# Latent-attention query tiles: a copy on ScalarE ahead of VectorE's two multiplies, and a statistic that waits for ScalarE alone

## The chip, the cores and the metric

The kernel runs on one NeuronCore of a Trainium2 chip. Its time is device microseconds of that core, from the first to the last of the program. The engines are TensorE (PE, with its weight loads PEld), VectorE (DVE), ScalarE (ACT), GpSimd (POOL) and SyncE (SP), which only issues transfers. Each has its own program, run in order; semaphores tie the programs together. Lower is better.

## The reference

A two-layer transformer block on 16 meta tokens and 512 tokens (T = 528 columns here, D = 1024). Each layer has a mixer of three attention branches (a forgetting one, a latent one called MLA, a sliding-window one), gated and merged, and a gated feed-forward with a short convolution. The change lies in the queries of the latent branch:

```python
q = (rms_norm(cq, mla_q_a_g) @ mla_w_q_up).reshape(B, L, MLA_HEADS, MLA_NOPE_DIM + MLA_ROPE_DIM)
q = rms_norm(q, mla_q_g)
q = jnp.concatenate([q[..., :MLA_NOPE_DIM], rope(q[..., MLA_NOPE_DIM:], pos)], axis=-1)
...
def rms_norm(x, g):
    y = xf * lax.rsqrt(jnp.mean(xf * xf, axis=-1, keepdims=True) + EPS)
    return (y * g.astype(jnp.float32)).astype(x.dtype)
```

So for each of 8 heads in each of 2 layers, a tile of 96 rows (64 plain, 32 turned by position) is squared for its mean square, multiplied by its gains, turned and scaled by the inverse root.

## The kernel before, in words

Everything is held transposed: features on partitions, the 528 tokens along the row. Float32 products are made of three passes over a high and a low part (`xh`, `xl` for activations, `wh`, `wl` for weights). Weights come in chunks of 8 blocks (128x1024). SP loads `raw`, DVE casts it to `wh` (L1707), POOL subtracts to `wl` in four instructions of 128x256 (L844), two chunks ahead of PE.

The mixer's projections are tiles of 128x528 in PSUM, in an order written by hand (`ORDER`); two slots of PSUM take turns, so a tile's products can start when the tile two before it has been taken from its slot. A planner (`mixer_plan`) lays a fixed order of steps for each engine against the row of weight blocks, with leads and lags in blocks; nothing is decided at run time. Tiles are named by kind: `mq` are the 8 query tiles of the latent branch (96 rows, and 32 more that hold the position rows swapped), `mk` its keys, `mv` its values, `g` and `y` gates and branch products. In each layer the query tiles come in the order mq1, mq0, mq2, mq3, mq4, mq5, mq6, mq7, spread over about 155 us.

What happens to an `mq` tile before the change:

- "done" on ACT (L1101): the square of rows 0 to 95, from PSUM to `sq`. On DVE: the multiply of the swapped rows 96 to 127 by the gain-and-angle table `gq` (L1867), then of rows 0 to 95 (L1869), both from PSUM into two of the three `rawt` buffers. The first waits for the tile and for the earlier holders of these buffers (`raw_taken`), the second also for ACT's square, so that the two engines are not on the same bank at once.
- "stat" on PE (L1412): the sum of squares over the rows, by a product with ones, written over the tile in its own PSUM slot. So it waits for the square (`squared`) and for DVE's second multiply (`query_turned`).
- Then ACT copies the sum out (`ssum`, L1043), which frees the slot, and makes a first inverse root in three steps (L1060 to L1062); DVE adds the swapped part ("turn", L1912), improves the root ("newton", L1725, L1728) and scales the tile ("norm", L1940); ACT and POOL split the result into high and low parts (L1043, L1015).

Other tiles that are normed (`mk`, for instance) are copied to `rawt` by ACT and then squared. Between these steps DVE also takes the running maxima of attention scores (step "M", L2000; "MM", L1978), adds masks (L2024), scales head outputs (L2036, L2041), and takes branch products out of PSUM (L1876, L1881). PE transposes the maxima of a job in step "NT" (L1544 to L1546), after the last of them. Gate, value and product tiles share the PSUM slots with the `mq` tiles.

Of the kernel before, what the change touches and what calls it, by code (L numbers as in the profile page):

```python
# [6 lines left out]
ALU = mybir.AluOpType  # L7
ACT = mybir.ActivationFunctionType

P = 128  # L10
# [9 lines left out]
HD = 64  # L20
ROPE = 32
MQ = HD + ROPE
# [388 lines left out]
def build(nc, W, H, PRM, CST, POS, OUT, SCR, counts):  # L411
# [47 lines left out]
    gq = sb("gq", [P, T])  # L459
# [12 lines left out]
    rawt = sb("rawt", [P, 3, T])  # L472
    sq = sb("sq", [P, 2, T])
# [40 lines left out]
    def full(slot):  # L514
        return ps[slot][:, CENTRE:CENTRE + T]
# [26 lines left out]
    tile_ready = S("tile_ready")  # L542
# [204 lines left out]
    with block as blk:  # L747
# [292 lines left out]
        def _(act):  # L1040

            def copy(out, in_):
                return nc.scalar.activation(out, in_, ACT.Copy)  # L1043
# [42 lines left out]
            for l in range(DEPTH):  # L1086
                for s in plan["act"]:
# [6 lines left out]
                    elif s[0] == "done":  # L1094
                        t = s[1]
                        if t.kind in NORMED:
                            act.wait_ge(tile_ready.sem, tile_ready.at(l, t.i))
                            if t.n >= 2:
                                act.wait_ge(stat_ready.sem, stat_ready.at(l, "sq", t.n - 2))
                            if t.kind == "mq":  # L1100
                                nc.scalar.activation(sq[0:MQ, t.n % 2, :], full(t.slot)[0:MQ, :],  # L1101
                                                     ACT.Square).then_inc(squared.sem, squared.tick((l, t.i)))
                            else:
                                for before in raw_before[t.i]:
                                    act.wait_ge(raw_taken.sem, raw_taken.at(l, before))
                                copy(rawt[:, t.raw, :], full(t.slot)).then_inc(copied.sem, copied.tick((l, t.i)))
                                nc.scalar.activation(sq[:, t.n % 2, :], full(t.slot),
                                                     ACT.Square).then_inc(squared.sem, squared.tick((l, t.i)))
                        elif t.kind == "ff":
                            act.wait_ge(tile_ready.sem, tile_ready.at(l, t.i))  # L1110
                            if l > 0:
                                act.wait_ge(heads_low.sem, heads_low.at(l - 1, len(JOBS) - 1))
                            copy(oraw[0:HEADS, 0:T], full(t.slot)[0:HEADS, :]).then_inc(
                                logit_taken.sem, logit_taken.tick((l,)))
                            copy(krt[HD:P, :], full(t.slot)[HD:P, :]).then_inc(
                                rope_copied.sem, rope_copied.tick((l,)))
                        elif t.kind == "mv":
                            act.wait_ge(tile_ready.sem, tile_ready.at(l, t.i))
                            n = value_sets.index(f"{t.kind}{t.m}")
                            if n > 0:  # L1120
                                act.wait_ge(values_tail.sem, values_tail.at(l, n - 1))
                            copy(vt[:, 1:T + 1], full(t.slot)).then_inc(
                                values_copied.sem, values_copied.tick((l, t.kind, t.m)))
# [254 lines left out]
        def _(pe):  # L1378
# [40 lines left out]
            for l in range(DEPTH):  # L1419
# [5 lines left out]
                for s in plan["pe"]:  # L1425
# [35 lines left out]
                    elif s[0] == "stat":  # L1461
                        t = s[1]
                        pe.wait_ge(squared.sem, squared.at(l, t.i))
                        if t.kind == "mq":
                            pe.wait_ge(query_turned.sem, query_turned.at(l, t.i))
                        if t.kind == "cq":
                            pe.wait_ge(squares_joined.sem, squares_joined.at(l))
                            ins = stat(t.slot, sq[:, t.n % 2, :], ones)
# [230 lines left out]
        def _(dve):  # L1699
# [104 lines left out]
            for l in range(DEPTH):  # L1804
                n_blocks = 0
                for s in plan["dve"]:
# [30 lines left out]
                    elif s[0] == "done":  # L1837
# [11 lines left out]
                        elif t.kind == "g":  # L1849
                            dve.wait_ge(tile_ready.sem, tile_ready.at(l, t.i))  # L1850
                            if t.m[0] == MLA and t.m[1] in G_STORED_IN_H:
                                dve.wait_ge(scores_ready.sem, scores_ready.at(l, len(JOBS) - 2, 1, KT - 1))
                            elif t.m[0] != FOX:
                                before = gate_before(t.m)
                                if before is None:
                                    dve.wait_ge(key_filled.sem, key_filled.at(l, FIRST_JOB[SWA] + 1))
                                else:
                                    dve.wait_ge(gate_used.sem, gate_used.at(l, "sum", *before))
                            nc.vector.scalar_tensor_tensor(
                                out=gate_tile(t.m), in0=src, scalar=-0.5 / D, in1=lrstd[:, :],  # L1860
                                op0=ALU.mult, op1=ALU.mult).then_inc(gate_taken.sem, gate_taken.tick((l,) + t.m))
                        elif t.kind == "mq":
                            dve.wait_ge(tile_ready.sem, tile_ready.at(l, t.i))
                            main, turned = rawt[:, t.raw, :], rawt[:, (t.raw + 1) % 3, :]
                            for before in raw_before[t.i]:
                                dve.wait_ge(raw_taken.sem, raw_taken.at(l, before))
                            nc.vector.tensor_tensor(turned[HD:MQ, :], src[MQ:P, :], gq[MQ:P, :], ALU.mult)  # L1867
                            dve.wait_ge(squared.sem, squared.at(l, t.i))
                            nc.vector.tensor_tensor(main[0:MQ, :], src[0:MQ, :], gq[0:MQ, :], ALU.mult).then_inc(  # L1869
                                query_turned.sem, query_turned.tick((l, t.i)))  # L1870
                        elif t.kind == "y":
                            br, d = t.m
                            gate = gate_tile(t.m)
                            dve.wait_ge(tile_ready.sem, tile_ready.at(l, t.i))
                            dve.wait_ge(gate_ready.sem, gate_ready.at(l, br, d))
                            nc.vector.scalar_tensor_tensor(out=gate, in0=gate, scalar=1.0, in1=src, op0=ALU.add,  # L1876
                                                           op1=ALU.mult).then_inc(
                                gate_used.sem, gate_used.tick((l, br, d)))
                            dve.wait_ge(gate_used.sem, gate_used.at(l, br, d))
                            if br != FOX:  # L1880
                                nc.vector.tensor_tensor(merged[:, d, :], merged[:, d, :], gate, ALU.add).then_inc(  # L1881
                                    gate_used.sem, gate_used.tick((l, "sum", br, d)))
                                dve.wait_ge(gate_used.sem, gate_used.at(l, "sum", br, d))
                            if br == MLA and d != Y_LAST[0]:
                                low_of_merged(l, Y_LAST[Y_LAST.index(d) - 1])
# [342 lines left out]
```

## Time and profile before

| what | value |
|---|---|
| time, median of 3 runs | 1951.73 us (1951.27 to 1952.45) |
| the profiled execution: its time, its span | 1950.57 us, 1948.7 us |
| busy, share of span | PE 97%, DVE 59%, POOL 53%, ACT 39% |
| granted TensorE clock, mean | 0.996 of full |
| chain that ended last | PE 82%, DVE 9%, POOL 4%, ACT 3% |

How to read the rows further down. A row of the timeline is: start in us, duration in us, engine, line, operation, out<-in by the program's names, shapes, xcount, and in brackets the idle time ahead of it on its engine and what ended that. A row of the waits is: who waited, for whom: us in total, times, longest us. A row of a tile's view is: line, engine, operation, count, shortest/median/longest ns, first and last start, shapes. A row of the stretches is: from:to, length, busy us (instructions) of PE, PEld, DVE, ACT, POOL, then the granted TensorE clock as a share of full speed (1.00 is 2.4 GHz, 0.5 is 1.2 GHz), then the DMA share and GB/s.

### The profile page before, as it was taken

How to read it: one execution, taken by the hardware profiler on the slowest of the kernel's cores; microseconds unless marked ns; L12 is line 12 of the kernel's file. 1: busy time of each engine (PE TensorE's matmuls, PEld its weight loads, DVE VectorE, ACT ScalarE, POOL GpSimd, SP SyncE). 2: the span in 40 equal slices, each digit the busy share in tenths (PEclk: the TensorE clock that was granted, in tenths of full speed). 3: DMA queues.
4: the chain of work that ended last, by engine and by line, in shares of the span. 5: the costliest groups of instructions: out<-in, count | busy, mean ns of one | idle time of the engine just before them, and what ended most of it. 6: DMA issues, size and time to landing. Idle time of an engine off the chain costs nothing.

```text
span 1948.7 us, 36280 instructions
## 1 busy us (share of the span) xinstructions
PE 1890.2 (97%) x14300; PEld 1799.0 (92%) x14300; DVE 1158.1 (59%) x2121; ACT 758.7 (39%) x1506; POOL 1024.3 (53%) x1310
## 2 busy tenths in 40 slices
PE   7899999999999999999998999999999999999999
PEld 7889998898999999999997899988989999999887
DVE  7666477887465556552246665778884656656411
ACT  5557656664323222210035566566643232222100
POOL 7756555444454444454567465554444544554553
PEclk9999999999999999999999999999999999999999
DMA  4211111111232222223232121121112323223322
GB/s 153 77 49 62 56 66 55 55 55 55 74 128 83 94 91 91 94 89 96 87 116 66 56 66 55 59 63 55 55 55 76 132 87 98 87 93 94 102 92 98
DMA packets 45090, 156.61 MB, mean 80 GB/s; under 512 B 5044, under 2 KB 5300, under 8 KB 44920
## 3 DMA queue, kind: packets, MB, share of 16 engines
q1 hardware_dynamic: 44776, 154.06, 24.6%
q8 instruction: 114, 1.87, 0.4%
q14 instruction: 56, 0.46, 0.1%
q10 hardware_dynamic: 144, 0.22, 0.0%
HBM read 149.94 MB, written 4.26 MB: 79 GB/s over the span
## 4 chain that ended last, share of the span: by engine, by line
PE 82%; DVE 9%; POOL 4%; ACT 3%; issue 2%; DMA 0%; DVEq 0%; ACTq 0%; POOLq 0%
PE ps L1393 21%; PE ps L1396 21%; PE ps L1398 21%; PE ps L1625 5%; PE ps L1412 2%; PE ps L1408 2%; PE ps L1404 2%; PE ps L1407 2%; POOL wl L844 2%; PE ps L1577 2%; DVE osum L2036 1%; PE ps L1536 1%; DVE ps L2000 1%; DVE wh L1707 1%; PE ps L1583 1%
## 5 line engine op out<-in xcount | busy, mean ns | idle before, releaser
L844 POOL TENSOR_TENSOR wl<-raw,wh 128x256 fp32r<-128x256 f32 x1076 | 789.9, 765 | 723.3 <-DVE wh L1707 715.3
L1393 PE MATMUL ps<-xh,wh 128*128 128x264 f32 (+1 forms) x2880 | 809.0, 302 | 19.6 <-DVE wl L1787 9.3
L1396 PE MATMUL ps<-xl,wh 128*128 128x264 f32 (+1 forms) x2880 | 762.6, 285 | 0.0
L1398 PE MATMUL ps<-xh,wl 128*128 128x264 f32 (+1 forms) x2880 | 583.2, 284 | 0.0
L1393 PEld LDWEIGHTS ps<-xh,wh 128*128 128x128 f32 x2880 | 545.5, 189 | 40.0 <-issue 26.2
L1396 PEld LDWEIGHTS ps<-xl,wh 128*128 128x128 f32 x2880 | 545.9, 190 | 18.2 <-issue 10.1
L1398 PEld LDWEIGHTS ps<-xh,wl 128*128 128x128 f32 x2880 | 450.2, 190 | 0.0
L1707 DVE CAST wh<-raw 128x1024 fp32r<-128x1024 f32 x270 | 206.1, 764 | 177.5 <-PE ps L1393 86.9
L2024 DVE TENSOR_TENSOR ps<-ps,cst 128x112 f32<-128x112 f32 (+1 forms) x192 | 67.3, 352 | 124.1 <-PE ps L1583 79.1
L1625 PE MATMUL ps<-pt,vx 128*128 128x512 f32 (+5 forms) x384 | 138.8, 443 | 2.1 <-ACT pt L1305 1.1
L1360 ACT ACTIVATE cv<-ps,prm 128x528 f32<-128x528 f32 (+1 forms) x44 | 34.6, 786 | 209.0 <-DVE ps L2082 209.0
L2082 DVE TENSOR_TENSOR ps<-ps,rstd 128x528 f32<-128x528 f32 (+1 forms) x88 | 62.1, 705 | 80.5 <-PE ps L1398 80.4
L1393 PE MATMUL ps<-oth,wh 128*128 128x264 f32 (+1 forms) x384 | 107.2, 301 | 0.4 <-DVE ssum L1834 0.2
L1307 ACT ACTIVATE pt<-ps 128x256 f32<-128x256 f32 (+4 forms) x176 | 71.8, 420 | 90.7 <-DVE ps L2024 89.7
L1396 PE MATMUL ps<-otl,wh 128*128 128x264 f32 (+1 forms) x384 | 101.2, 284 | 0.0
L1396 PE MATMUL ps<-al,wh 128*128 128x264 f32 x352 | 93.0, 285 | 0.0
L1393 PE MATMUL ps<-ah,wh 128*128 128x264 f32 x352 | 92.9, 284 | 0.0
L2036 DVE RECIPROCAL osum<-osum 128x132 f32<-128x132 f32 x96 | 89.9, 959 | 1.0
L1398 PE MATMUL ps<-oth,wl 128*128 128x264 f32 (+1 forms) x384 | 77.5, 283 | 0.0
L1536 PE MATMUL ps<-xk,xq 96*128 96x400 f32 (+13 forms) x256 | 70.4, 296 | 7.2 <-DVE nmx L2000 5.9
L1393 PEld LDWEIGHTS ps<-oth,wh 128*128 128x128 f32 x384 | 72.6, 189 | 2.9 <-DVE ssum L1834 0.7
L1396 PEld LDWEIGHTS ps<-otl,wh 128*128 128x128 f32 x384 | 72.6, 189 | 1.1 <-issue 0.5
(198 smaller groups left out, 3385.8 us busy)
## 6 DMA issues: line engine op xcount, KB each, us to landing
raw<-weights SPq DMA_DIRECT2D x270, 512.0 KB, 3.5
h<-tokens SPq DMA_DIRECT2D x4, 528.0 KB, 6.7
h<-tokens SPq DMA_DIRECT2D x8, 264.0 KB, 5.4
residual<-h SPq DMA_DIRECT2D x8, 264.0 KB, 5.0
h<-residual SPq DMA_DIRECT2D x8, 264.0 KB, 5.7
out<-h SPq DMA_DIRECT2D x8, 256.0 KB, 4.5
cst<-constants SPq DMA_DIRECT2D x1, 820.0 KB
gsb<-constants SPq DMA_DIRECT2D x2, 264.0 KB, 7.2
```

The lines of the kernel that those rows point to most:

```text
L844: ins = nc.gpsimd.tensor_tensor(wl[c % SPLIT][:, part], raw[:, c % RAW, part], wh[c % SPLIT][:, part].bitcast(F32), ALU.subtract)
L1307: ins = nc.scalar.activation(pt[0:nk, i, 0:nq], bank[0:nk, 0:nq], ACT.Exp)
L1393: a = nc.tensor.matmul(out, a_hi, x_hi[:, sl], start=first, stop=False)
L1396: nc.tensor.matmul(out, a_hi, x_lo[:, sl], start=False, stop=False)
L1398: ins = nc.tensor.matmul(out, a_lo, x_hi[:, sl], start=False, stop=last)
L1404: a = nc.tensor.matmul(out, a_hi, x_hi, start=first, stop=False)
L1536: ins = nc.tensor.matmul(bank[:, col:col + nk], xq[rows, i, e, q], xk[rows, i, e, k0:k0 + nk], start=True, stop=True)
L1625: ins = nc.tensor.matmul(heads_out[:, c:c + nq], vals, pt[:, i, 0:nq], start=t == 0, stop=t == KT - 1)
L1707: nc.vector.tensor_copy(wh[c % SPLIT][:, :], raw[:, c % RAW, :]).then_inc(s_hi, 1)
L2024: nc.vector.tensor_tensor(sc, sc, cst[0:nk, a:a + n], ALU.add).then_inc(scores_masked.sem, scores_masked.tick((l, j, e, t)))
L2036: nc.vector.reciprocal(osum[:, a:a + T // 4], osum[:, a:a + T // 4]).then_inc(dve_step.sem, dve_step.tick((l, "recip", j, q)))
L2082: nc.vector.tensor_tensor(src[:, skip:T], src[:, skip:T], rstd[:, skip:T], ALU.mult).then_inc(up_scaled.sem, up_scaled.tick((l, t)))
```

## The change

For `mq` tiles, ACT now copies the whole tile to `rawt` first and then squares it, as it does for other kinds; DVE's two multiplies read that copy in `rawt` and write `rawt` (the second in place); the statistic on PE waits for the square alone. ACT's copy takes over DVE's wait for the earlier holders of the `rawt` buffers.

```diff
@@ ScalarE, "done" @@
-                            if t.kind == "mq":
-                                nc.scalar.activation(sq[0:MQ, t.n % 2, :], full(t.slot)[0:MQ, :],
-                                                     ACT.Square).then_inc(squared.sem, squared.tick((l, t.i)))
-                            else:
-                                for before in raw_before[t.i]:
-                                    act.wait_ge(raw_taken.sem, raw_taken.at(l, before))
-                                copy(rawt[:, t.raw, :], full(t.slot)).then_inc(copied.sem, copied.tick((l, t.i)))
-                                nc.scalar.activation(sq[:, t.n % 2, :], full(t.slot),
-                                                     ACT.Square).then_inc(squared.sem, squared.tick((l, t.i)))
+                            for before in raw_before[t.i]:
+                                act.wait_ge(raw_taken.sem, raw_taken.at(l, before))
+                            copy(rawt[:, t.raw, :], full(t.slot)).then_inc(copied.sem, copied.tick((l, t.i)))
+                            rows = slice(0, MQ) if t.kind == "mq" else slice(0, P)
+                            nc.scalar.activation(sq[rows, t.n % 2, :], full(t.slot)[rows, :],
+                                                 ACT.Square).then_inc(squared.sem, squared.tick((l, t.i)))
@@ TensorE, "stat" @@
                         pe.wait_ge(squared.sem, squared.at(l, t.i))
-                        if t.kind == "mq":
-                            pe.wait_ge(query_turned.sem, query_turned.at(l, t.i))
@@ VectorE, "done" @@
                         elif t.kind == "mq":
-                            dve.wait_ge(tile_ready.sem, tile_ready.at(l, t.i))
                             main, turned = rawt[:, t.raw, :], rawt[:, (t.raw + 1) % 3, :]
                             for before in raw_before[t.i]:
                                 dve.wait_ge(raw_taken.sem, raw_taken.at(l, before))
-                            nc.vector.tensor_tensor(turned[HD:MQ, :], src[MQ:P, :], gq[MQ:P, :], ALU.mult)
-                            dve.wait_ge(squared.sem, squared.at(l, t.i))
-                            nc.vector.tensor_tensor(main[0:MQ, :], src[0:MQ, :], gq[0:MQ, :], ALU.mult).then_inc(
+                            dve.wait_ge(copied.sem, copied.at(l, t.i))
+                            nc.vector.tensor_tensor(turned[HD:MQ, :], main[MQ:P, :], gq[MQ:P, :], ALU.mult)
+                            nc.vector.tensor_tensor(main[0:MQ, :], main[0:MQ, :], gq[0:MQ, :], ALU.mult).then_inc(
                                 query_turned.sem, query_turned.tick((l, t.i)))
```

On ScalarE, at tile mq0 of the first layer (the square, with the copies of the values `vx` and of the query `xq` behind it), the program before reads:

```order
L1101 ACTIVATE sq<-ps 96x528 [waits statistic_ready,tile_ready]
L1043 ACTIVATE vx<-ps 17x64 [waits product_done,key_rows_zeroed,values_transposed]
L1043 ACTIVATE vx<-ps 128x4x64
L1043 ACTIVATE vx<-ps 17x64
L1043 ACTIVATE vx<-ps 128x4x64
L1043 ACTIVATE vx<-ps 17x64 [waits product_done,key_rows_zeroed,values_tail_transposed]
L1043 ACTIVATE vx<-ps 17x64
L1043 ACTIVATE xq<-q_87 96x528 [waits tile_scaled_down,scores_ready]
L1043 ACTIVATE ssum<-ps 128x528 [waits statistic_ready,tile_scaled_down]
```

and the changed one:

```order
L1043 ACTIVATE rawt<-ps 128x528 [waits tile_scaled_down,statistic_ready,tile_ready]
L1104 ACTIVATE sq<-ps 96x528
L1043 ACTIVATE vx<-ps 17x64 [waits product_done,key_rows_zeroed,values_transposed]
L1043 ACTIVATE vx<-ps 128x4x64
L1043 ACTIVATE vx<-ps 17x64
L1043 ACTIVATE vx<-ps 128x4x64
L1043 ACTIVATE vx<-ps 17x64 [waits product_done,key_rows_zeroed,values_tail_transposed]
L1043 ACTIVATE vx<-ps 17x64
L1043 ACTIVATE xq<-q_87 96x528 [waits tile_scaled_down,scores_ready]
L1043 ACTIVATE ssum<-ps 128x528 [waits statistic_ready,tile_scaled_down]
```

The copy stands ahead of the square and brings the wait `tile_scaled_down` (which is `raw_taken`, DVE's norm of an earlier tile) with it, ahead of the value copies; nothing else moved.

On VectorE, at tile mq1 of the first layer (the two multiplies, two maxima behind them, then the head sums, and at the end the branch product L1876 whose slot PE wants), the program before reads:

```order
L1867 TENSOR_TENSOR rawt<-ps,gq 32x528 [waits tile_scaled_down,tile_ready]
L1869 TENSOR_TENSOR rawt<-ps,gq 96x528 [waits tile_squared]
L2000 ISA ps,nm_99<-ps,cst,nsink 128x144 [waits scores_for_max]
L2000 ISA nm_99 128x1
L2000 ISA ps,nmx<-ps,cst,nsink 128x272 [waits scores_for_max]
L2000 ISA nmx 128x1
L2032 TENSOR_TENSOR osum<-osum 128x18 [waits meta_heads_copied,heads_copied]
L2032 TENSOR_TENSOR oraw<-oraw 128x18
L2036 RECIPROCAL osum<-osum 128x132 [waits dve_step]
L1912 TENSOR_TENSOR rawt<-rawt 32x528 [waits query_turned]
L2036 RECIPROCAL osum<-osum 128x132
L1876 SCALAR_TENSOR_TENSOR merged<-merged,ps 128x528 [waits gate_ready,tile_ready]
```

and the changed one, whose later lines are the same but for line numbers:

```order
L1862 TENSOR_TENSOR rawt<-rawt,gq 32x528 [waits tile_copied,tile_scaled_down]
L1863 TENSOR_TENSOR rawt<-rawt,gq 96x528
L1994 ISA ps,nm_99<-ps,cst,nsink 128x144 [waits scores_for_max]
L1994 ISA nm_99 128x1
L1994 ISA ps,nmx<-ps,cst,nsink 128x272 [waits scores_for_max]
```

The place in the order is the same; the first multiply waits for ACT's copy in place of the tile, the second waits for nothing more, and both take `rawt` and not `ps` as their first input.

## Rows read from the trace of the kernel before

**Rows 1.** Stretches: the latent branch of layer 0.

```profile
305.00:460.00 155.00, 148.90 (x1081) 137.58 (x1080) 130.14 (x263) 94.99 (x198) 72.81 (x84) 0.99 0.17 55
```

**Rows 2.** Waits of the whole span: DVE's masks for scores, PE's statistic.

```profile
DVE ps L2024 <- PE ps L1580: 43.7, 39, 4.8
...
PE ps L1412 <- DVE rawt L1869: 8.3, 8, 2.0
```

**Rows 3.** Tile view of rawt: ACT's copies, DVE's first multiply, the add.

```profile
L1043 ACT ACTIVATE rawt<-ps x40: 590/610/614, 23.7 to 1427.8; 128x528 f32<-128x528 f32 x40
...
L1867 DVE TENSOR_TENSOR rawt<-ps,gq x16: 711/712/714, 312.0 to 1422.4; 32x528 f32<-32x528 f32 x16
...
L1912 DVE TENSOR_TENSOR rawt<-rawt x16: 700/982/1584, 315.9 to 1424.8; 32x528 f32<-32x528 f32 x16
```

**Rows 4.** Timeline: DVE and POOL on SBUF at once, at two places.

```profile
326.56 1.32 POOL L1015 TENSOR_TENSOR yq<-q,xq 96x528 fp32r<-96x528 f32 x1
326.85 1.58 DVE L1912 TENSOR_TENSOR rawt<-rawt 32x528 f32<-32x528 f32 x1
...
466.31 3.31 POOL L1024 TENSOR_TENSOR yk<-q,xk 96x528 fp32r<-96x528 f32 x2 [4.89 <-ACT xk L1043]
466.93 1.50 DVE L1707 CAST wh<-raw 128x1024 fp32r<-128x1024 f32 x1
```

**Rows 5.** Timeline around tile mq1, layer 0.

```profile
311.83 2.81 POOL L844 TENSOR_TENSOR wl<-raw,wh 128x256 fp32r<-128x256 f32 x4 [8.04 <-DVE wh L1707]
312.00 0.71 DVE L1867 TENSOR_TENSOR rawt<-ps,gq 32x528 f32<-32x528 f32 x1
312.19 0.60 ACT L1101 ACTIVATE sq<-ps 96x528 f32<-96x528 f32 x1
...
318.30 0.39 PE L1393 MATMUL ps<-lath,wh 128*128 128x264 f32 x1 [0.44 <-DVE merged L1876]
```

**Rows 6.** Timeline around tile mq0, layer 0.

```profile
322.25 0.70 DVE L1940 TENSOR_TENSOR q<-rawt,rstd 96x528 f32<-96x528 f32 x1
...
325.17 1.13 PE L1412 MATMUL ps<-sq,cst 96*128 96x264 f32 x4 [1.33 <-DVE rawt L1869]
```

**Rows 7.** Around tile mq2, layer 0: timeline rows, and a stretch.

```profile
350.66 2.86 POOL L1024 TENSOR_TENSOR yk<-q,xk 96x528 fp32r<-96x528 f32 x2 [7.44 <-ACT xk L1043]
...
352.38 0.71 DVE L1867 TENSOR_TENSOR rawt<-ps,gq 32x528 f32<-32x528 f32 x1
...
364.84 0.39 PE L1536 MATMUL ps<-xk,xq 96*128 96x264 f32 x1 [1.01 <-DVE nmx L2000]
352.30:364.80 12.50, 11.36 (x88) 10.81 (x86) 12.29 (x23) 6.97 (x15) 6.95 (x8) 1.00 0.16 43
```

**Rows 8.** Timeline behind tiles mq3 and mq5, layer 0.

```profile
372.46 0.70 DVE L1876 SCALAR_TENSOR_TENSOR gsb<-gsb,ps 128x528 f32<-128x528 f32 x1 [0.69 <-PE ps L1398]
...
411.94 0.25 DVE L1978 CUSTOM_DVE_ANT_0 ps<-ps,cst 16x16 f32<-16x16 f32 x1
...
412.35 0.28 PE L1544 MATMUL ps<-cst,nm 128*128 128x128 f32 x1
```

**Rows 9.** Behind mq7 in layers 0 and 1: timeline rows and stretches.

```profile
449.02 1.13 PE L1412 MATMUL ps<-sq,cst 96*128 96x264 f32 x4 [1.97 <-DVE rawt L1869]
...
454.71 0.27 PE L1544 MATMUL ps<-cst,nm 128*128 128x128 f32 x1
...
1423.97 1.13 PE L1412 MATMUL ps<-sq,cst 96*128 96x264 f32 x4 [2.02 <-DVE rawt L1869]
...
1427.75 0.21 DVE L1978 CUSTOM_DVE_ANT_0 ps<-ps,cst 16x16 f32<-16x16 f32 x1
...
1428.27 0.27 PE L1544 MATMUL ps<-cst,nm 128*128 128x128 f32 x1
450.00:454.00 4.00, 4.00 (x23) 3.98 (x22) 2.62 (x5) 3.63 (x6) 0.27 (x1) 0.57 0.43 135
1425.00:1429.00 4.00, 4.00 (x35) 3.82 (x34) 3.83 (x11) 3.68 (x7) 0.22 (x1) 1.00 0.38 131
```

## The prediction

> **What bounds the kernel now.** I began with the stretches of the latent branch, the only place that the change touches [rows 1]. Over its 155 us PE is busy 148.90 us and DVE 130.14: PE sets the pace, but DVE is close behind, and where DVE has a backlog PE waits for it. The view of waits then gives what the change aims at: PE's statistic waited 8.3 us in total for DVE's multiply, at 8 of the 16 tiles [rows 2]. That is the most which removing this wait can return directly. It is 0.43% of the span, and about 0.2% is what a measurement of this kernel can tell from no change.
>
> Third, the timeline at each tile, asking which wait of PE follows and what DVE does meanwhile. Behind mq2, DVE is busy 12.29 of 12.50 us, up to the maxima for which PE waits 1.01 us at 364.84 [rows 7]: every delay of DVE in this stretch arrives at PE in full. Behind mq5 the last maximum ends at 412.19 and PE's transpose of the maxima starts at 412.35 [rows 8]; behind mq7 of layer 1 it is 427.96 and 428.27 after the thousand [rows 9]. There PE does not show a wait, because it has just lost the same time at the statistic. So the statistic's wait stands in front of a second one, for the same late engine.
>
> **The change, part by part.** 16 tiles, 8 in each layer.
>
> *ACT's copy.* 16 more copies of 128x528 at 610 ns [rows 3], about 9.8 us of ACT, which is busy 94.99 us of 155 [rows 1]: hidden, except where something behind it is late. The statistic then needs copy and square, some 1.2 us after ACT gets to the tile; where PE did not wait before, I cost this at nothing, since three weight blocks lie between a tile's end and its statistic.
>
> *DVE's multiplies.* The same number, but their first input moves from PSUM to SBUF. Alone they would last as long as before: the add, with the same 32x528 and both inputs in SBUF, has a minimum of 700 ns against 712 for the multiply from PSUM [rows 3]. By the Trainium skill (VectorE: DVE Perf Modes, the TRN2 errata) an instruction from SBUF is charged 58 fixed cycles and one from PSUM 120, so 62 cycles, an estimated 65 ns for each, 2 us over the 32; the two rows show 12 ns, and I go by them.
>
> The spread matters more than the minimum. The first multiply, from PSUM, keeps within 3 ns over 16 tiles. The add, all in SBUF, goes from 700 to 1584 [rows 3]. The timeline shows why: POOL's subtraction holds from 326.56 to 327.88, the add starts at 326.85 and ends at 328.43, that is 0.55 us after POOL [rows 4]. So an instruction of DVE with both inputs in SBUF stands still until the running one of POOL ends, and then takes its 0.55. POOL waits too: its two subtractions at 466.31 take 3.31 us where 1.32 each would do, with DVE's cast between them [rows 4]; they take turns. Both multiplies move into this class, and POOL is busy 72.81 of the 155 us [rows 1]. The Trainium skill (SBUF — State Buffer, Who interferes with whom) lets a DVE instruction with two SBUF inputs and a GpSimd instruction that reads SBUF exclude each other in full, whichever issues first; it speaks against this change, and by it the sum would be the one below.
>
> Tile by tile, layer 0 (layer 1 repeats it):
>
> - **mq1.** ACT gets to the tile at 312.19 [rows 5], so the copy is done at 312.80 and DVE starts 0.8 us later than its 312.00. POOL runs four subtractions of 0.70 from 311.83. The first multiply waits for the second of these (to 313.23) and ends at 313.8, the second for the third (to 314.4) and ends at 314.95. It would have ended at 313.52, so DVE is 1.4 us later, with some 0.15 of slack behind. The branch product L1876 stands in this queue, and PE already waits 0.44 us for it at 318.30: **1.3 us lost**. Without blocking 0.6; up to 2.3 if DVE's head sums then meet POOL's next instruction.
> - **mq0.** Here the copy must wait for the norm of mq1, which ends at 322.95, as the `rawt` buffers are shared. Copy and square then end at 324.1 and the statistic starts at about 324.2 instead of 325.17 [rows 6]. Of the 1.33 us of wait, **0.9 us is gained**; as little as 0.4 if DVE's delay passes on through the heads' copy.
> - **mq2.** POOL's second subtraction of the pair at 350.66 ends at 353.52, the multiply starts at 352.38 [rows 7]: 1.1 us of standing still, then POOL's weight subtraction takes a turn ahead of the second one, together 1.5. All of it arrives at PE's wait at 364.84, which already was a wait for DVE: **1.45 us lost**, 0 without blocking. The 0.2 us returned at this tile's statistic is given back there.
> - **mq3.** The first multiply waits for the copy and both for POOL, 1.55 us together. DVE has 0.69 us idle behind it [rows 8] and a little more before the transpose: **0.6 us lost**, between 0 and 1.1.
> - **mq4, mq6.** DVE becomes about 1.1 us later, but what follows are masks for which it waits for PE's scores, 43.7 us over 39 of them, 1.1 each [rows 2]; that takes it up: nothing. Without this cover it would be 1.1 us each.
> - **mq5.** PE no longer waits at the statistic (about 0.5 us) and reaches the transpose sooner, but the last maximum comes no sooner, it comes later: 0.5 at the multiplies, more if the branch sum then meets POOL's head subtraction. **0.8 us lost**, between 0 and 1.25.
> - **mq7.** PE's wait of 1.97 us at 449.02 goes, and comes back at the transpose, as does the 2.02 of layer 1. In layer 0 TensorE's clock fell in this place: granted 0.57 of full speed from 450 to 454 (1.2 GHz most of the time) where the same stretch of layer 1 had 1.00 [rows 9]. From the statistic to the transpose that makes 454.71 - 449.02 = 5.69 us against 1428.27 - 1423.97 = 4.30, so 1.4 us. Without the fall and with DVE 0.6 later through POOL, layer 0 **gains 1.0**; layer 1, whose maxima end at 1427.96 and whose transpose starts at 1428.27, **loses 0.4**.
>
> Sum of layer 0: 1.3 - 0.9 + 1.45 + 0.6 + 0.8 - 1.0 = 2.25 lost. Layer 1: the same with +0.4 in place of -1.0, 3.65. Together 5.9 us.
>
> *The clock.* Longer single waits of PE come with this: 1.0 + 1.45 at 364.84 and about 2.1 at the transpose behind mq7, in both layers; four of over 2 us. Of the two waits of this size that are shown, at mq7, one was followed by a fall and one was not. I take two falls of 1.4 us, 2.8; none and four are the bounds (0 to 5.6). That is 8.7 us on the profiled execution's 1950.57, or 1959.3. Its time stands 1.2 under the median of the three runs, so against these I say **1960 us**.
>
> **The rivals.**
>
> *The statistic was the real wait* (chance 0.14): DVE would have room behind it, and POOL would stand in the way only seldom. For it speaks that all eight waits name DVE's multiply and nothing else, and that at mq4 and mq6 DVE does go idle. Against it stands the filled stretch behind mq2. It would give back 8.3 and the fall of 1.4: 1942. It decides if DVE's total delay at a tile stays under 0.3 us.
>
> *A wait is only moved* (0.24): no blocking to speak of, PE waits at the transpose instead of the statistic, and mq0's gain pays for mq1's late start. The bounds without blocking give 0.6 - 0.9 at each mq1 and mq0, 0 at mq2, mq3 and mq5, and for mq7 the 1.4 or nothing: between 1949 and 1953. It is what a change to a second wait for the same engine does when it costs that engine nothing.
>
> *Blocking*, the forecast (0.62 in all): 1953 to 1968, by the bounds above: the upper end of each term in both layers is 4.6 - 0.8 + 3 + 2.2 + 2.5, mq7 -0.6, and 5.6 for the clock, 16.5. Its own range is 1954 to 1967.
>
> **How the numbers follow.** The likeliest case gives 1960. The upper end, 1967, leaves out 0.04 of the blocking case; the lower, 1949, leaves out the first rival. Slower by over 0.2% means above 1955.6: nearly all of the blocking case, 0.58. Within 0.2%: the moved wait and the lower end of blocking, 0.28. Faster: 0.14.
>
> **What would show it.** In the changed profile the two multiplies should have medians near 1.1 us and a spread from 0.70 to over 1.5, and the weight subtractions on POOL should be longer at these places. The statistic's waits should be gone but at mq0, where ScalarE ends it after 0.4 us. New or longer waits of PE should stand at the branch product behind mq1 (1.7 us), at the maximum behind mq2 (2.5), and at the transposes behind mq3, mq5 and mq7 (0.6, 1.3, 2). ACT's busy time should rise by 9 to 10 us with nothing waiting for it. I am wrong if the multiplies stay near 0.7 us, or if the transposes show no wait: then the backlog of DVE did not reach PE. The least certain are the meetings of DVE and POOL: a shift of 0.1 us in either decides whether an instruction stands still for 0.7 us, and a loss early in the layer shifts none of the later meetings only so long as DVE, POOL and PE shift together.

## The result and the profile after

The changed kernel takes 1961.95 us (median of 4 runs, 1960.63 to 1962.49) against 1951.5 for the kernel before: a ratio of 1.0052, with a 95% interval of 1.004 to 1.0064. It is slower by about 10.4 us. Run again on another occasion it took 1961.67, a ratio of 1.0056 (1.0043 to 1.0068).

The stretch of the latent branch in layer 0, and behind it a stretch of layer 1 just behind tile mq1, in the changed kernel; the columns are those of [rows 1]:

```profile
305.00:460.00 155.00, 145.76 (x1043) 133.25 (x1042) 133.62 (x262) 95.54 (x197) 77.98 (x80) 0.99 0.18 55
1298.00:1308.00 10.00, 9.22 (x42) 7.76 (x42) 9.57 (x16) 4.50 (x12) 2.47 (x4) 0.66 0.14 50
```

Against [rows 1], PE is busy 3.1 us less in the same 155 us, DVE 3.5 and POOL 5.2 more. Over the whole span POOL's busy time rises by 16.2 us and DVE's by 8.5, though neither got work; ACT's, which got 16 copies, by 7.9.

Where PE waits now, from the view of waits, and the tile's own instructions:

```profile
PE ps L1390 <- DVE gsb L1870: 7.6, 6, 2.3
PE ps L1531 <- DVE nmx L1994: 7.2, 6, 2.1
...
PE ps L1539 <- DVE nm L1972: 2.0, 4, 0.7
...
PE ps L1390 <- POOL latl L1007: 1.6, 2, 0.8
PE ps L1531 <- DVE nma L1994: 1.4, 2, 0.8
```

```profile
L1862 DVE TENSOR_TENSOR rawt<-rawt,gq x16: 702/922/1722, 313.4 to 1434.0; 32x528 f32<-32x528 f32 x16
L1863 DVE TENSOR_TENSOR rawt<-rawt,gq x16: 705/1144/1153, 314.3 to 1434.7; 96x528 f32<-96x528 f32 x16
```

The statistic's 8.3 us of wait for DVE [rows 2] are gone, all of them. In their place stand waits for the gate products L1870, for the maxima (nmx was 5.9 us over 4 before, nma had none), for the last maximum (nm was 0.5) and for POOL's low part of the latent row. The two multiplies, 711 to 714 ns before [rows 3] (the second 703 to 705), now spread to 1.7 us. Summed over all 32 they take 34.6 us in place of 22.7.

Tile mq1 of layer 0, rows of the timeline:

```profile
312.26 3.74 POOL L844 TENSOR_TENSOR wl<-raw,wh 128x256 fp32r<-128x256 f32 x4 [8.02 <-DVE wh L1702]
...
313.36 0.89 DVE L1862 TENSOR_TENSOR rawt<-rawt,gq 32x528 f32<-32x528 f32 x1 [0.96 <-ACT rawt L1043]
...
314.27 1.15 DVE L1863 TENSOR_TENSOR rawt<-rawt,gq 96x528 f32<-96x528 f32 x1
...
316.14 1.35 POOL L1007 TENSOR_TENSOR latl<-q,lath 128x528 fp32r<-128x528 f32 x1
...
317.64 0.36 PE L1390 MATMUL ps<-lath,wh 128*128 128x264 f32 x1 [0.78 <-POOL latl L1007]
```

DVE sits idle 0.96 us for the copy, then DVE and POOL take turns: POOL's four subtractions take 3.74 us in place of 2.81 [rows 5], the subtraction behind them comes late, and PE waits for that one. At 319.68 PE waits another 0.43 us, for the branch product, about as long as before (0.44).

Tile mq2 of layer 0, and the waits of PE behind it:

```profile
351.78 2.85 POOL L1024 TENSOR_TENSOR yk<-q,xk 96x528 fp32r<-96x528 f32 x2 [7.43 <-ACT xk L1043]
...
353.48 1.71 DVE L1862 TENSOR_TENSOR rawt<-rawt,gq 32x528 f32<-32x528 f32 x1
...
355.21 1.14 DVE L1863 TENSOR_TENSOR rawt<-rawt,gq 96x528 f32<-96x528 f32 x1
...
361.94 0.39 PE L1531 MATMUL ps<-xk,xq 96*128 96x272 f32 x1 [0.60 <-DVE nma L1994]
...
364.46 0.33 PE L1531 MATMUL ps<-xk,xq 96*128 96x144 f32 x1 [0.67 <-DVE nmx L1994]
...
367.38 0.39 PE L1531 MATMUL ps<-xk,xq 96*128 96x264 f32 x1 [1.07 <-DVE nmx L1994]
```

POOL's subtraction ends at 354.63 and the multiply 0.56 us later. The 1.4 us that both multiplies lose come out at three maxima behind them, where one wait of 1.01 stood [rows 7].

Tiles mq3, mq5 and mq7, layer 0, then mq7 of layer 1, the waits of PE and what the statistic does:

```profile
376.77 0.39 PE L1390 MATMUL ps<-xh,wh 128*128 128x264 f32 x1 [0.78 <-DVE gsb L1870]
...
414.23 0.39 PE L1390 MATMUL ps<-xh,wh 128*128 128x264 f32 x1 [0.56 <-DVE gsb L1870]
...
416.79 0.33 PE L1539 MATMUL ps<-cst,nm 128*128 128x128 f32 x1 [0.71 <-DVE nm L1972]
...
451.44 1.05 PE L1409 MATMUL ps<-sq,cst 96*128 96x264 f32 x4
...
456.50 0.39 PE L1390 MATMUL ps<-xh,wh 128*128 128x264 f32 x1 [2.25 <-DVE gsb L1870]
...
1438.51 0.38 PE L1390 MATMUL ps<-xh,wh 128*128 128x250 f32 x1 [2.30 <-DVE gsb L1870]
```

At mq7 the statistic starts at once, and 5 us later PE stands still for 2.25 us, where it had stood 1.97 at the statistic [rows 9]: the same late engine, one step further on.

### The profile page after: what moved, and what is told of

It reads as the page before. It is cut to its first block, busy times and chain, and to the rows that moved or that the text cites. A ratio compares the mean times of both kernels' runs of the same rounds, so it can differ in the third digit from the quotient of the medians.

```text
span 1960.7 us, 36296 instructions
## 1 busy us (share of the span) xinstructions
PE 1897.6 (97%) x14300; PEld 1804.3 (92%) x14300; DVE 1166.6 (59%) x2121; ACT 766.6 (39%) x1522; POOL 1040.5 (53%) x1310
## 4 chain that ended last, share of the span: by engine, by line
PE 82%; DVE 8%; POOL 4%; ACT 3%; issue 2%; DMA 0%; DVEq 0%; ACTq 0%; POOLq 0%
PE ps L1390 21%; PE ps L1393 21%; PE ps L1395 21%; PE ps L1620 5%; PE ps L1405 2%; PE ps L1401 2%; PE ps L1404 2%; PE ps L1409 2%; POOL wl L844 2%; PE ps L1572 2%; PE ps L1531 1%; DVE osum L2030 1%; PE ps L1578 1%; DVE wh L1702 1%; DVE ps L1994 1%
## 5 line engine op out<-in xcount | busy, mean ns | idle before, releaser
L844 POOL TENSOR_TENSOR wl<-raw,wh 128x256 fp32r<-128x256 f32 x1076 | 807.1, 782 | 720.4 <-DVE wh L1702 712.4
```

Of the source, the lines that this page charges most:

```text
L844: ins = nc.gpsimd.tensor_tensor(wl[c % SPLIT][:, part], raw[:, c % RAW, part], wh[c % SPLIT][:, part].bitcast(F32), ALU.subtract)
```

## The experiments

All were timed against the kernel before. e1 to e3 take the change apart: first ScalarE's copy, then VectorE's late start, then the operand, and last (from e3 to the changed kernel) the removed wait.

**e1, the copy alone.** To the kernel before:

```diff
-                            if t.kind == "mq":
-                                nc.scalar.activation(sq[0:MQ, ...
...
+                            for before in raw_before[t.i]:
+                                act.wait_ge(raw_taken.sem, ...
+                            rows = slice(0, MQ) if t.kind == "mq" else slice(0, P)
+                            copy(rawt[rows, t.raw, :], full(t.slot)[rows, :]).then_inc(copied.sem, ...)
+                            nc.scalar.activation(sq[rows, ...
```

> The kernel before, with ScalarE's copy of rows 0 to 95 of each query tile to rawt put ahead of the square; VectorE still multiplies from PSUM and TensorE still waits for both. This is the price of the copy alone. Blocking (VectorE's SBUF multiplies and GpSimd take turns) says that the copy is nearly free: 0.4 us lost at each mq1, because the second multiply waits for a square that comes 0.5 us later, nothing elsewhere, so 1950 to 1953.5 and within 0.2% of the kernel before. If instead ScalarE's 9.8 us of extra work are what costs (its late squares, late copies of lath, late sums), then most of the changed kernel's 10.5 us appears here: 1957 or more.

Measured 1957.78 us, 1.0032 (1.002 to 1.0045): a miss. The first row is a head sum at mq1 of layer 0 in the kernel before; then follow the timeline of e1 there and, from its view of stretches, the 8 us behind it:

```profile
314.58 0.18 DVE L2032 TENSOR_TENSOR osum<-osum 128x18 f32<-128x18 f32 x1
```

```profile
313.44 0.70 DVE L1866 TENSOR_TENSOR rawt<-ps,gq 96x528 f32<-96x528 f32 x1 [0.61 <-ACT sq L1104]
...
314.90 1.31 POOL L1007 TENSOR_TENSOR latl<-q,lath 128x528 fp32r<-128x528 f32 x1
...
315.19 1.06 DVE L2029 TENSOR_TENSOR osum<-osum 128x18 f32<-128x18 f32 x1 [0.28 <-ACT oraw L1043]
...
319.71 0.59 PE L1390 MATMUL ps<-lath,wh 128*128 128x264 f32 x1 [1.75 <-DVE merged L1873]
```

```profile
318.00:326.00 8.00, 6.29 (x24) 5.38 (x25) 7.82 (x15) 2.66 (x6) 0.96 (x2) 0.59 0.00 1
```

The second multiply waits 0.61 us for the square. That small delay puts the head sum of 128x18, which takes 0.18 before, beside POOL's subtraction, where it takes 1.06, and the branch product is late: PE waits 1.75 us for it, in place of 0.44. Behind this wait the granted clock is 0.59 (for the most part 1.2 GHz, half of full speed); the kernel before has 1.00 in the same stretch. The same happens in layer 1, and there the clock also falls behind mq7 (1428 to 1432 us). So the 6.1 us follow, in this trace, from a delay of 0.6 us in each layer, by way of POOL and above all the clock: of the 5.6 us by which the trace is longer than that of the kernel before, the two longer waits make 2.6 and the three falls (behind mq1 in both layers, behind mq7 in layer 1) 5.8, and 3.1 come back, as the statistic of mq0 then waits no longer. Nothing else of ScalarE's 9.8 us of extra work costs PE more than 0.25 us at a tile.

**e2, the late start.** e1 with the whole tile copied, and on VectorE:

```diff
-                            dve.wait_ge(tile_ready.sem, tile_ready.at(l, t.i))
+                            dve.wait_ge(copied.sem, copied.at(l, t.i))
```

> As e1, with the whole tile copied, and VectorE's first multiply waits for that copy, as in the changed kernel, but both multiplies still read PSUM (the second waits for the square) and TensorE still waits for both. This adds the late start and nothing of SBUF. Blocking says 0.7 us lost at each mq1 and 0.3 at each mq3, where VectorE got to the tile before ScalarE's copy, and nothing where VectorE comes late anyway: about 2 us, 1952 to 1955, and the multiplies keep within 0.70 to 0.75 us. If the late start is the cause, 1958 to 1962.

Measured 1957.47 us, 1.0033 (1.002 to 1.0045): no different from e1, since the second multiply already waited for ScalarE there. The multiplies keep to 703 to 714 ns. The forecast missed for the reason shown in e1: it counted 0.7 us at mq1 and neither the head sum nor the clock.

**e3, the operand, with the wait kept.** The changed kernel with

```diff
+                        if t.kind == "mq":
+                            pe.wait_ge(query_turned.sem, query_turned.at(l, t.i))
```

> The changed kernel with the statistic's wait for VectorE put back. The step from e2 to this is the operand alone, SBUF in place of PSUM; the step from this to the changed kernel (1961.95) is the wait alone. Blocking with a moved wait says that the operand costs 8 us or more and the removed wait returned little, because PE met VectorE again within three blocks at mq2, mq5 and mq7; only mq0's 1 to 1.5 us per layer comes back: 1963 to 1966. If the removed wait was worth its 8.3 us, and the loss comes from something else, 1969 or more. If the operand is free, 1953 to 1956.

Measured 1968.74 us, 1.009 (1.0076 to 1.0103). From the view of waits of e3:

```profile
PE ps L1409 <- DVE rawt L1865: 19.7, 14, 2.5
```

e2 and e3 have the same copies, the same late start and the same wait of PE; the operand differs, PSUM in one and SBUF in the other. (VectorE's second multiply has a wait for the square in e2 and none in e3, but in e2's trace it never stood idle for it.) The operand costs 11.3 us, close to the 11.9 that the 32 multiplies got longer. The statistic then waits 19.7 us at 14 tiles. Taking this wait away, which gives the changed kernel, returns 6.8 us. So this forecast missed: 1 to 4 us were expected to return, and the figure is close to the rival's. But it is a third of the 19.7 us that the wait shows in e3, and with the blocking it has to be set against 11.3.

**Weights' low parts cut, before and after.** Both kernels, with

```diff
+                width = 16 if 34 <= c <= 50 or 168 <= c <= 186 else CW // 4
                 for a in range(0, CW, CW // 4):
-                    part = slice(a, a + CW // 4)
+                    part = slice(a, a + width)
```

> The kernel before, with GpSimd's subtractions for the low part of the weights cut from 128x256 to 128x16 each in the chunks of the latent branch (chunks 34 to 50 and 168 to 186); the rest of these low parts is left as it was, so it leaves out most of the low part of these weights. It takes GpSimd off VectorE's way and nothing else. By itself 1945 to 1951: only a few adds and casts of VectorE met these subtractions. It is there to be compared with the next.

> The changed kernel with the same cut, so the same part left out. If it is GpSimd's subtractions that hold up VectorE's multiplies from SBUF, 28 of the 32 (all but the four first ones that meet the subtraction of the query's or key's low part, at mq2 and mq6) fall to 0.70 to 0.75 us, VectorE loses no more than 1.7 us at mq2 and at mq6, and the difference to the kernel before with the same cut shrinks from 10.5 us to between -4 and +3 (the removed wait against the late start and a fall of the clock). If reading SBUF is slow in itself, or the late start or ScalarE is the cause, the difference stays at 8 or more.

Measured 1947.6 (0.9981, 0.9972 to 0.999) and 1953.82 us (1.0011, 1.0003 to 1.002). The multiplies of the changed kernel with the cut, in the tile's view:

```profile
L1863 DVE TENSOR_TENSOR rawt<-rawt,gq x16: 703/703/1726, 314.1 to 1424.5; 32x528 f32<-32x528 f32 x16
L1864 DVE TENSOR_TENSOR rawt<-rawt,gq x16: 703/704/707, 314.8 to 1425.2; 96x528 f32<-96x528 f32 x16
```

28 of 32 are back at 0.70 us, and the four at 1.72 are those beside the key's subtraction, at mq2 and mq6. So the longer multiplies are POOL's doing and nothing that SBUF does by itself. The difference of the kernels fell from 10.4 to 6.2 us, between the two forecasts: 4.2 us go with POOL's subtractions, and more than half of the loss stays without them. Tile by tile, in the two traces, mq3's loss is gone and 0.45 us stay at mq5; 1.0 stays at mq2, where one multiply is still held up, and about 0.7 at mq1, net of what mq0 returns. Here the statistic's wait (7.7 us in the kernel before with the cut) is gone, no multiply stands still but those four, and still nothing is won. PE's waits moved as they did with blocking: PE is 2.2 us sooner at mq7's statistic in layer 0, and loses 1.8 at the gate product behind it. The late start makes the branch product behind mq1 wait 1.16 and 1.22 us in place of 0.38 and 0.43, and the clock falls behind both.

**e8, the cast behind the multiplies.** The changed kernel with

```diff
-                if n % BLK == 0 and n > 0:
-                    high_part(n // BLK + AHEAD)
+                c = n // BLK + AHEAD
+                later = 2 if 34 <= c <= 50 or 168 <= c <= 186 else 0
+                if n % BLK == later and n > 0:
+                    high_part(c)
```

> The changed kernel, with VectorE's cast of the weight chunks of the latent branch two blocks later, so behind the multiplies instead of right ahead of them; GpSimd's four subtractions, which wait for the cast, then start behind the multiplies. No work is added or left out. If turns with GpSimd are the cause, the multiplies fall to 0.70 to 0.75 but at mq2 and mq6, and up to 8 us come back: 1953 to 1957. If the subtractions only meet other VectorE instructions in SBUF instead (the add, the reciprocals, the head sums), the loss stays: 1959 to 1964.

Measured 1973.17 us, 1.0109 (1.0095 to 1.0123): slower than anything else here and outside both forecasts. Most multiplies did fall to 0.70 us (medians 704 and 705 ns). At mq1 of layer 0 the timeline shows why that did not help:

```profile
315.93 3.29 POOL L844 TENSOR_TENSOR wl<-raw,wh 128x256 fp32r<-128x256 f32 x4 [10.73 <-DVE wh L1702]
...
319.35 1.30 POOL L1007 TENSOR_TENSOR latl<-q,lath 128x528 fp32r<-128x528 f32 x1
...
320.80 0.36 PE L1390 MATMUL ps<-lath,wh 128*128 128x264 f32 x1 [3.44 <-POOL latl L1007]
```

The later cast starts the four subtractions later, the latent row's is queued behind them, and PE waits 3.44 us for it. I had asked what POOL would meet, and not what is queued behind POOL's subtractions. Behind mq1 the other tiles are no faster than in the changed kernel either: the add, for one, has a median of 930 ns in place of 865.

**e9 and e10, single tiles.** The three edits are made only where `t.m != 1` (e9) or `t.m == 0` (e10); the other tiles stay as before.

> The changed kernel, with tile mq1 of each layer handled as before (square alone, multiplies from PSUM, both waits). At mq1 the changed kernel lost 1.1 and 0.9 us, at GpSimd's low part of the latent row, and in layer 1 the clock fell behind that wait, for 3.0 us, of which the missing wait at mq0's statistic took up 1.5. If the tiles' losses stand by themselves, all of this comes back: 3 to 4 us, 1957.5 to 1959. If the loss only moves to the next tile, 1961 to 1963.

> The kernel before, with the change at mq0 alone, the one tile where TensorE gained by the changed trace (0.95 us at the statistic, 0.35 and 0.33 of it given back behind it). If the tiles stand by themselves, 0.3 to 1.4 us per layer are gained: 1949 to 1951.5, hardly to be told from before. If VectorE's delay of 2 us at this tile comes back later, 1952 to 1954.

e9: 1959.34 us, 1.0041 (1.0028 to 1.0053), 2.3 less than the changed kernel beside it and just above the forecast. Against that one's trace PE gains 0.95 us at mq1 in each layer, and the losses of the other tiles stay within 0.05 us, but for mq0 of layer 0, whose gain of 0.3 is gone: most of them stand by themselves. (Its fall of the clock behind mq7 of layer 1 is longer, which takes 1.3 us back in this trace.) The fall of the clock at mq1 of layer 1 was not there to be gained, for it was in the first trace of the changed kernel and not in the second. e10: 1951.74, 1.0002 (0.9993 to 1.0011), between its two forecasts. The tile that gains at its statistic gains nothing for the kernel: in its trace PE gains 0.95 us there in layer 0 and has lost all of it again 10 us later, and in layer 1 0.25 stays.

**e6, one multiply.** From the kernel before; nothing of the change is in it:

```diff
-                            nc.vector.tensor_tensor(turned[HD:MQ, :], src[MQ:P, :], gq[MQ:P, :], ALU.mult)
                             dve.wait_ge(squared.sem, squared.at(l, t.i))
-                            nc.vector.tensor_tensor(main[0:MQ, :], src[0:MQ, :], gq[0:MQ, :], ALU.mult).then_inc(
+                            nc.vector.tensor_tensor(main, src, gq[:, :], ALU.mult).then_inc(
@@ ScalarE, "stat" @@
+                        if t.kind == "mq":
+                            act.wait_ge(query_turned.sem, query_turned.at(l, t.i))
+                            copy(rawt[HD:MQ, (t.raw + 1) % 3, :], rawt[MQ:P, t.raw, :]).then_inc(
+                                shifted.sem, shifted.tick((l, t.i)))
@@ VectorE, "turn" @@
-                        dve.wait_ge(query_turned.sem, query_turned.at(l, t.i))
+                        dve.wait_ge(shifted.sem, shifted.at(l, t.i))
```

> Another way for the same place: from the kernel before, VectorE takes the tile out of PSUM with one multiply of all 128 rows instead of two, and ScalarE copies rows 96 to 127 of the result to rows 64 to 95 of the second buffer ahead of its copy of the sum, for the add. VectorE has 0.71 us less per tile, none of it moves to SBUF, and the statistic's wait stays. If VectorE's backlog is what PE waits for, the waits at mq0, mq2, mq5 and mq7 shrink by 0.7, 0.2, 0.5 and 0.7, and the maximum behind mq2 by up to 0.7: 2.5 us per layer, 5 in all, 1945 to 1948, and the clock's fall at mq7 of layer 0 may go too. If the shift on ScalarE delays the add and the sum instead (0.6 us each, at mq4 and mq6 above all), nothing is won: 1951 to 1954.

Measured 1946.83 us, 0.9976 (0.9967 to 0.9985): faster than both kernels, and within the forecast. In its trace:

```profile
L1873 DVE TENSOR_TENSOR rawt<-ps,gq x16: 694/704/709, 313.6 to 1418.9; 128x528 f32<-128x528 f32 x16
```

```profile
PE ps L1417 <- DVE rawt L1873: 3.3, 4, 1.2
```

128 rows take as long as 32 or 96 did, so one instruction of 0.71 us per tile is gone. The statistic's wait shrinks from 8.3 us to 3.3 without being removed, and the kernel is 4.8 us faster, since VectorE comes sooner to what stands behind it as well (the maximum behind mq2: 0.59 us of wait in place of 1.01). Part of the gain is the clock: behind mq7 of layer 0 the trace has no fall, and PE gains 2.0 us there against 0.7 in layer 1, where the kernel before has none either. About 0.4 us is lost at each of mq4 and mq6, at the copy of the sum.

**e7 and e11, two variants of it.** e7 puts the shift behind the copy of the sum at mq4 and mq6. e11 puts one multiply and the shift into the changed kernel (`tensor_tensor(main, main, gq[:, :], ALU.mult)`).

> The kernel with one multiply per tile (1946.83), with ScalarE's shift behind the copy of the sum, not ahead of it, at mq4 and mq6. There the copy of the sum came 0.6 us late and TensorE lost 0.65 to 0.75 us at the next use of the slot, in both layers. If that is so, 2.5 us come back and the add, for which VectorE then waits, has room: 1943 to 1945.5. If the later add delays the scale of the tile, nothing is won or some is lost: 1946 to 1949.

> The change together with one multiply per tile: ScalarE copies and squares, VectorE multiplies all 128 rows once in SBUF, ScalarE shifts 32 rows for the add, the statistic waits for ScalarE alone. VectorE meets GpSimd in one multiply per tile and not in two, so about half of the operand's 11 us is left, and the late start stays. If the removed wait pays once VectorE has less to do, 1943 to 1946, under the kernel with one multiply and the wait (1946.83). If operand and late start still cost more than the wait, 1950 to 1956.

e7: 1948.61 us, 0.9986 (0.9977 to 0.9995), nothing won. At mq4 and mq6 of layer 0 PE's product in the freed slot starts 0.68 and 0.70 us sooner than in e6, as forecast, but within 4 us 0.78 and 0.96 are lost again, since the exponentials behind the shift come later (PE waits 0.32 and 0.51 us for them). e11: 1950.24 us, 0.9995 (0.9986 to 1.0004): no gain over the kernel before and 3.4 us more than e6, so copy, operand and late start cost more than the wait gives back even with half of the multiplies.

**The changed kernel again.**

> The changed kernel once more, beside the three above on one chip: 1960.5 to 1962.5, as before. Its falls of the clock may lie elsewhere in the span.

1961.67 us. Its profile has a span of 1958.6 us, 2.1 less than the first, and no fall of the clock behind mq1 of layer 1, but one behind mq7 there:

```profile
1298.00:1308.00 10.00, 9.01 (x63) 7.86 (x64) 9.57 (x21) 5.96 (x16) 4.22 (x5) 1.00 0.01 2
1434.00:1440.00 6.00, 5.08 (x30) 5.01 (x31) 4.81 (x13) 2.98 (x9) 1.66 (x3) 0.72 0.29 87
```

## Why the forecast held, step by step

How much later PE does the same work than in the kernel before, tile by tile (differences of the starts of the same PE instruction, in the second trace of the changed kernel, where no fall of the clock lies between mq1 and mq6; each tile's figure runs from a stretch ahead of it to a stretch behind it), in us lost:

| tile | predicted, layer 0 | measured, layers 0 and 1 | where |
|---|---|---|---|
| mq1 | 1.3 | 0.95, 0.95 | POOL's latent subtraction |
| mq0 | -0.9 | -0.3, -0.25 | statistic -0.95, the sum's copy and the probabilities behind it +0.65 |
| mq2 | 1.45 | 1.45, 1.45 | three maxima |
| mq3 | 0.6 | 1.0, 1.15 | gate product |
| mq4 | 0 | -0.05, -0.1 | |
| mq5 | 0.8 | 1.0, 0.95 | gate product, last maximum |
| mq6 | 0 | 0.05, 0.2 | |
| mq7 | -1.0 (layer 1: +0.4) | 0.1, 0.3 | gate product |
| sum | 2.25 and 3.65 | 4.2 and 4.65 | |
| clock | 2.8 in all | 0.4, 1.55 | behind mq7; in layer 0 the kernel before has a fall there too |

Together that is 10.8 us; 0.95 of it comes back between the layers, at a wait for a weight's low part that the change does not touch, and the two spans differ by 9.9.

**Blocking** carried the prediction, and e2, e3 and the cut weights show it as a cause: with the wait kept the operand alone costs 11.3 us, POOL's part of it can be taken away, and then the multiplies are back at 0.70. It is not the only one: without POOL's weight subtractions 6.2 of the 10.4 us stay, where the prediction's bounds without blocking had nothing but the late start at mq1 and the clock. About 2 of these 6.2 are blocking still, by POOL's other subtractions at mq2. By the Trainium skill (SBUF — State Buffer, Who interferes with whom) a DVE instruction with at most one SBUF input, outside the modes that use both of its port pairs, does not contend with GpSimd, and one with two does with a GpSimd instruction that reads SBUF; the traces agree, 703 to 714 ns with PSUM as one input and up to 1722 without. Away from POOL the operand costs nothing either way: in the two kernels with the cut weights the medians are 703 ns in SBUF and 712 in PSUM for 32 rows, 704 and 704 for 96. By the Trainium skill (VectorE: DVE Perf Modes, the TRN2 errata) an instruction from SBUF would be an estimated 65 ns shorter; these medians differ by 9 and 0.

**The wait stands in front of a second one**: shown. It was worth most at mq7, and there 2.2 us gained at the statistic became 2.3 lost behind it. Where the step missed is the place. I had read mq3, mq5 and mq7 at the transposes; PE met DVE one step sooner, at the gate product L1870, whose slot it needs, and at mq3 and mq7 the transposes show no wait. The prediction had named that as a sign that DVE's backlog did not reach PE; it did reach it, at another instruction. At mq3 I also took 0.69 us of DVE's idle time ahead of that product for slack. It was DVE waiting for PE; PE itself wanted the slot 0.12 us after the product's end. This makes 1.0 to 1.15 lost and not 0.6.

**mq1** was right as a loss, but by way of POOL: I let POOL's four subtractions grow longer and did not follow to whom POOL was late. **mq0** did gain 0.95 at the statistic, with 0.38 left to ScalarE as forecast, and gave 0.65 back through ScalarE's queue, which the sum had at nothing and only the bound let in.

**mq7 and the clock** is the term that was mis-sized. I let layer 0 gain 1.0, because the fall of the clock would go with the wait. The wait came back 5 us later and the fall with it: the granted clock is 0.57 from 450 to 454 before [rows 9], and 0.66 from 456 to 460 in the first trace after. Nor did the maximum behind mq2 become a long wait; it became three of 0.60 to 1.07. New falls did come, 1.55 us in the second trace and 4.6 in the first (3.1 behind waits of 0.80 and 0.44 us at mq1 of layer 1, of which 1.6 came back at mq0, and 1.5 at 1096 us), against 2.8 forecast.

So 8.85 us lost at the tiles in place of 5.9, partly at other places than I named, and a clock term that changes from one execution to the next; that the 1960 us came out so near 1962, with the sum's terms off on both sides, is in part luck. Of the rivals, "the statistic was the real wait" fell with the result and with the cut weights, where the wait goes and nothing is won, and "a wait is only moved" holds as one half of the cause, but without the operand's cost 6 us are lost, not zero, as e2 (with the wait kept) and the cut weights showed: a late start of 0.6 us at mq1 is not harmless.

What stays open: why the clock fell behind some waits of 0.8 us and not behind twins of the same length. And the parts of the change add up only in the order in which they were run (+6.1, -0.3, +11.3, -6.8 us): e1's falls of the clock behind mq1 are not in the second trace of the changed kernel, so how much of its 10.4 us is due to ScalarE's copy, which the prediction had at nothing, is not shown.

## What to carry to other kernels

Before you remove a wait, look for the next instruction for which the waiting engine needs the same late engine; if it lies close and the late engine has no idle time between, try to make that engine's work shorter and leave the wait, as e6 did here. Before you move an operand from PSUM to SBUF, count what of GpSimd's SBUF work lies beside the instruction, and follow who waits for GpSimd. And look at what a delay of half a microsecond brushes against: here it took a 0.18 us instruction to 1.06.

## What the runs showed of the hardware

In turns with DVE's SBUF multiplies, at mq1 of layer 0, one of POOL's 128x256 subtractions takes 1.20 us in place of 0.74, and DVE's second multiply takes 1.15 in place of 0.70: both pay. A fall of the clock does not follow from the length of one wait alone: after 2.30 us at mq7 of layer 1 the clock stayed at full speed in the first trace of the changed kernel and fell to 0.72 (1434 to 1440) in the second, after 2.29.
